# Order of weight loads and row reads ahead of the experts

## The edit

The last positions are waited for ahead of the gate and up loads of set 3. The down load of set 3 is put behind the reads of the rows of experts 1 to 3, and the loads of set 4 now also wait until the first of these reads has landed.

```diff
             sp.wait_ge(*PE.after("acc", "w_out21", NT - 1))
+            sp.wait_ge(*DVE.after("pos", NT - 1))
             load_up(sp, 3, 3, gu_in[3])
-            load_down(sp, 3, 3, dn_in[3])
             sp.wait_ge(scattered, 16 * 2 * NT)
             for e in range(1, X_BUFS + 1):
                 sp.dma_start(xe[:, e % X_BUFS, :], expert_rows(x_rows, expert_of(e))).then_inc(xe_in[e % X_BUFS], 16)
+            load_down(sp, 3, 3, dn_in[3])
+            sp.wait_ge(xe_in[1], 16)
             sp.wait_ge(*PE.after("xT", 0, 1))
             load_up(sp, 4, 4, gu_in[4])
             load_down(sp, 4, 4, dn_in[4])
```

## What the kernel has to compute

```python
g_sel = jnp.argmax(hf @ w_r1 + b_r1, axis=-1)          # group of a token
e_prob = jax.nn.softmax(e_logits, axis=-1)             # of the 4 experts of that group
top_p, top_i = lax.top_k(e_prob, EXPERT_TOPK)          # 2 of them
...
hid = silu(einsum('nd,edf->nef', hf, w_gate)) * einsum('nd,edf->nef', hf, w_up)
hid = hid * combine[..., None]
out = einsum('nef,efd->nd', hid, w_down)               # D = 1024, F = 256, 16 experts
```

## Where the time went without the edit

| what | us |
|---|---|
| time, median of 3 runs | 1362.96 |
| lowest to highest | 1361.05 to 1363.81 |
| the profiled execution's own time | 1363.94 |
| span of its trace | 1362.1 |
| TensorE busy | 1289.9 (95%) |
| VectorE busy | 640.1 (47%) |
| ScalarE busy | 625.7 (46%) |
| GpSimd busy | 416.9 (31%) |

### Profiler output for the unedited kernel

One profiled execution on the slowest core, in us unless ns is written; L12 is line 12 of the kernel. 1 busy time (PEld: TensorE's weight loads), 2 busy tenths in 40 slices (PEclk: granted clock), 3 DMA queues, 4 the chain that ended last, 5 costly groups with the idle time before them and its releaser, 6 DMA issues.

```text
span 1362.1 us, 16946 instructions
## 1 busy us (share of the span) xinstructions
PE 1289.9 (95%) x6321; PEld 998.1 (73%) x6321; DVE 640.1 (47%) x1408; ACT 625.7 (46%) x1099; POOL 416.9 (31%) x211
## 2 busy tenths in 40 slices
PE   6999989989989999999999998999999999899997
PEld 5798666467768777775887886888787788677674
DVE  3365353643320135236898444213532333777776
ACT  5444534343552547445333544323443224577772
POOL 4273232024664331232532222443303441200003
PEclk9999989999999999999999999999999999899999
DMA  5233433123445231221332111342106450899955
GB/s 169 75 106 107 122 111 117 43 95 115 146 112 172 76 88 37 63 77 47 109 100 70 47 47 55 116 154 77 55 1 216 148 220 3 331 404 412 421 192 203
DMA packets 76462, 179.13 MB, mean 132 GB/s; under 512 B 11201, under 2 KB 22775, under 8 KB 69719
## 3 DMA queue, kind: packets, MB, share of 16 engines
q1 hardware_dynamic: 68672, 164.96, 35.7%
q0 software_dynamic: 2592, 8.40, 1.7%
q10 hardware_dynamic: 5110, 4.62, 1.2%
HBM read 152.79 MB, written 25.17 MB: 131 GB/s over the span
## 4 chain that ended last, share of the span: by engine, by line
PE 71%; DVE 7%; issue 3%; ACT 3%; POOL 1%; DMA 1%; DVEq 0%; ACTq 0%; POOLq 0%
PE ps L1067 18%; PE ps L1068 17%; PE ps L1069 17%; PE ps L1607 4%; PE ps L1473 1%; PE ps L1456 1%; PE ps L1591 1%; PE ps L1233 1%; DVE work L2792 1%; PE ps L1429 1%; DVE best L2790 1%; PE ps L1501 1%; PE ps L1463 1%; POOL yg L1019 1%; PE ps L1521 1%
## 5 line engine op out<-in xcount | busy, mean ns | idle before, releaser
L934 POOL TENSOR_TENSOR w_lo<-raw,w_hi 128x1024 fp32r<-128x1024 f32 (+1 forms) x158 | 378.2, 2407 | 728.0 <-ACT w_hi L1834 720.3
L1067 PE MATMUL ps<-w_hi,act_hi 128*128 128x512 f32 (+1 forms) x560 | 234.6, 419 | 5.2 <-DVE probT_m L3231 2.3
L1834 ACT ACTIVATE w_hi<-raw 128x1024 fp32r<-128x1024 f32 (+1 forms) x158 | 160.2, 1033 | 157.5 <-PE ps L1069 145.5
L1068 PE MATMUL ps<-w_lo,act_hi 128*128 128x512 f32 (+1 forms) x560 | 220.5, 394 | 0.0
L1069 PE MATMUL ps<-w_hi,act_lo 128*128 128x512 f32 (+1 forms) x560 | 219.7, 392 | 0.0
L1067 PEld LDWEIGHTS ps<-w_hi,act_hi 128*128 128x128 f32 (+1 forms) x560 | 105.1, 188 | 43.0 <-issue 12.4
L1067 PE MATMUL ps<-w_hi,mix_hi 128*128 128x512 f32 x320 | 131.6, 411 | 3.2 <-DVE mix_lo L2561 1.8
L1069 PE MATMUL ps<-w_hi,mix_lo 128*128 128x512 f32 x320 | 126.3, 395 | 0.0
L1068 PE MATMUL ps<-w_lo,mix_hi 128*128 128x512 f32 x320 | 126.3, 395 | 0.0
L1069 PEld LDWEIGHTS ps<-w_hi,act_lo 128*128 128x128 f32 (+1 forms) x560 | 104.8, 187 | 25.1
L1068 PEld LDWEIGHTS ps<-w_lo,act_hi 128*128 128x128 f32 (+1 forms) x560 | 104.9, 187 | 24.5 <-issue 1.8
(11 more groups left out here) (479 smaller groups left out, 2106.6 us busy)
## 6 DMA issues: line engine op xcount, KB each, us to landing
raw<-in_w_in SPq DMA_DIRECT2D x92, 512.0 KB, 3.6
gu<-in_w_gate SPq DMA_DIRECT2D x16, 1024.0 KB, 7.6
gu<-in_w_up SPq DMA_DIRECT2D x16, 1024.0 KB, 9.8
dn<-in_w_down SPq DMA_DIRECT2D x16, 1024.0 KB, 9.9
x_rows<-zeros SPq DMA_DIRECT2D x16, 512.0 KB, 5.2
raw<-in_w_out SPq DMA_DIRECT2D x16, 512.0 KB, 4.3
raw<-in_w_mem_kv SPq DMA_DIRECT2D x16, 512.0 KB, 3.8
xe<-x_rows SPq DMA_DIRECT2D x15, 512.0 KB, 10.5
```

The lines of the kernel that those rows point to most:

```text
L934: pool.tensor_tensor(lo[:, 0:a], raw[:, g % RAW_SLOTS, 0:a], hi[:, 0:a].bitcast(F32), ALU.subtract).then_inc(*POOL.done(("w_lo", g)))
L1067: pe.matmul(dst, l_hi, r_hi, start=start, stop=False, skip_group_check=skip)
L1068: pe.matmul(dst, l_hi, r_lo, start=False, stop=False, skip_group_check=skip)
L1834: nc.scalar.activation(split_slot(g)[0][:, 0:a], raw[:, g % RAW_SLOTS, 0:a], ACTF.Copy).then_inc(*ACT.done(("w_hi", g)))
```

## On the chip

The kernel needs nearly the same time, 0.49% more.

The changed kernel is slower: 1370.01 us in the median of four runs (1369.49 to 1370.36), beside 1362.86 us for the kernel before (four runs, one more than in the table above), a ratio of 1.0049 with a 95% interval from 1.0035 to 1.0063, which is 4.8 to 8.6 us. The profiled execution took 1369.49 us, its span is 1367.7 us.

The account below looks back on a forecast made before the run. It took the end to be set by a memory chain: positions, last scatter, first row read, TensorE's transposes. Landing +2.2 us and set 4 held back -0.2 us gave +2.0 us on 1362.96: 1365.0 us, range 1362.2 to 1367.8.

Parts of the forecast that it names:

- the path: Positions, last scatter landing (4.05 us), row read (4.05 us), transposes, then 10.01 us per expert: changes reach the end one to one.
- the kind of the loss: At the last scatters: 2 MB of gate and up weights moved beside them delay the last landing, about 2.2 us.
- the size of that term: Delay of the last scatter's landing: 5.0 us of weight transfer less some 2.8 us of room, about +2.2 us.
- the room: Spare DMA bandwidth in 1172 to 1180.5 us: about a third of 8.5 us, some 2.8 us.
- the gain: At the first row read: putting set 4 behind its landing saves perhaps 0.2 us.

## Review

### Why the prediction was wrong

**What set the result.** The change made the kernel 7.15 us slower (1362.86 to 1370.01) because 2 MB of expert weights, which used to be issued in the idle time before the positions, now run beside the last four scatters of token rows, and the row read of the second expert, without which TensorE cannot go on, hangs on the landing of the last of these. It landed in 10.03 us instead of 4.05. With the wait for the positions alone taken out again it landed in 4.1 us and the kernel took 1363.27 us (ratio to before 1.0005, 0.9992 to 1.0017); with 1 MB beside the scatters 8.06 us and 1367.59 us, with 3 MB 12.29 us and 1372.29 us. With the loads put behind the row reads altogether, later than in the change but beside no scatter, it took 1363.00 us.

**Right: the path.** The prediction said that the chain positions, last scatter, row read, transposes sets the end and that a delay in it is passed on one to one, since TensorE then repeats a fixed step of 10.01 us per expert. The step was 10.01 us again, and the transposes, which began 5.10 us later at the second expert, were still 4.89 us late some experts on. (The rows read are those of the second expert, not of the first, as the prediction has it; the first expert's are gathered by TensorE.)

**Right: the kind of the loss.** It forecast that the gate and up weights would share the DMA engines with the last scatters and push the last landing back.

**Wrong: the size of that term.** The step that failed is the room taken off the transfer. The prediction took 5.0 us of transfer for the 2 MB and subtracted 2.8 us of room said to lie in the stretch of the scatters, which left 2.2 us and a forecast of 1365.0 us; the landing moved by 5.98 us. The room was read from a slice of 8.05 us (1176.9 to 1184.9 us, 263 GB/s of 421; the third taken from that is nearer 3/8, or 3.2 us), which holds the last scatters, the wait for the last landing, and the first part of the row reads. Room after the last scatter is of no use to it. At a grain of half a microsecond the scatters alone move 360 GB/s from 1174.5 to 1180 us, of 421 reached later, so the room was (421 - 360) x 5.5 us = 0.34 MB, or 0.8 us. That makes 5.0 - 0.8 = 4.2 us. Of the remaining 1.8 us, the traces place about 0.9 us at the start of the collision: the first 16 load packets, as many as there are DMA engines, took 1.25 us each, where those of 1176 to 1178 us took 0.31 us. The scatters were slow to get going there: from the issue of the first of the four the engines needed 1.8 us to reach 401 GB/s in the kernel before, and 3.2 us to reach 369 GB/s in the changed one. The rest stays open. The single megabyte points to a price for the start too: it cost 4.0 us, each further one 2.0 and 2.3, and its packets took 0.51 us each in 1176 to 1178 us.

**Wrong and small: the gain.** The 0.2 us that was to come from holding set 4 back until the first rows have landed did not come; the row read took 4.07 us with set 4 held back and 4.05 us with set 4 queued behind it. So the weights queued behind the read in the same queue had not slowed it by anything these two traces show.

**Not the cause.** The later loads: with down of set 3 behind the row reads and set 4 behind the landing of the first, but gate and up early, the kernel took 1363.27 us. Nor the clock of TensorE: it was idle 6.08 us before the transposes instead of 1.63, and its granted clock fell to 0.50 of full speed, the lower level of 1.2 GHz, in 1188 to 1192 us, but from the transposes of the second expert to those of the third it took 9.30 us (1189.84 to 1199.14), against 9.49 before (1184.74 to 1194.23), where it also ran at the lower level for a while (0.50 in 1189 to 1190 us). Of the 7.15 us, the traces place 5.98 in the landing; the rest, about 1 us, is within the interval of the timing (4.8 to 8.6 us), and no run here separates it.

**How the two queues share.** In 1176 to 1178 us of the changed kernel the loads had 71 packets with 0.58 MB and the scatters 67 packets with 0.27 MB. The Trainium skill, page "DMA: Bandwidth & Descriptors", section "Queues, rings and completion order", says that each DMA engine goes round-robin between the queues it has work for, one packet at a time. The trace agrees in this stretch on the turns: nearly equal packets, and so two thirds of the bytes to the queue with the larger ones. A packet of that section of the Trainium skill is a group of descriptors, typically some 9 to 17; what the profile counts is here a piece of 8 KB or 4 KB, and whether the two are the same no run shows. The kernel with a single load beside the scatters decides nothing on it: for 2 us the loads had 60 packets and the scatters none, but whether the scatters' queue had packets ready for the engines then, the trace does not show.

The trace of the kernel before already held a warning that the prediction did not use: its third and fourth scatters, issued at 1160.03 and 1161.30 us just as set 3 was loaded, needed 11.2 and 13.6 us to land, where the first, alone, needed 3.5. Nothing waited for them then. The issue lines of its DMA views around the first, the third and the fourth (count, median us to landing):

```profile
x_rows<-xs_ffn,pos POOLq DMA_INDIRECT x1, 3.5
x_rows<-xs_ffn,pos POOLq DMA_INDIRECT x1, 11.2
x_rows<-xs_ffn,pos POOLq DMA_INDIRECT x1, 13.6
```

### What to carry to other kernels

A load that must not delay a transfer belongs where nothing hangs on the DMA engines, in the idle time ahead of it or behind it, and a wait that only moves it later can move it into the one stretch where it hurts. Before bulk loads are put beside a transfer on the critical path, look up how long the same kind of transfer took elsewhere in the trace with loads beside it, one by one and not by the median. Room on the DMA engines counts only up to the landing that is waited for, so it is read at a grain finer than that transfer.

### What the runs showed of the hardware

A scatter of 512 KB by GpSimd's queue does not always share with a load that starts between it and the one before; at the start of the collision it can stand still. With one load of 1 MB beside the last scatters their queue moved no byte from 1176 to 1178 us, 0.12 MB in the next 2 us and, with the load through, 0.84 MB in the 2 us after that. While it stood, the load alone kept the engines 95% busy with 246 GB/s, where the traffic of the expert stage reaches 421: its packets of 8 KB took 0.51 us each, where load packets that shared the engines with scatters in the changed kernel took 0.31 us. So the busy share does not tell the rate. The kernel before shows the same around its third and fourth scatter: in its DMA view of 1162 to 1164 us the loads have 0.57 MB and the scatters' queue 16 packets of next to nothing (a packet's whole time counts where it starts, so a share can pass 100%).

```profile
q1 hardware_dynamic: 69, 0.57, 102.2%
q0 software_dynamic: 16, 0.00, 0.3%
```

In the changed kernel, with two loads, no such stretch is seen: from 1174 to 1176 us the loads have 36 packets and the scatters 43. Why the scatters wait in the one case and not in the other, and why the load is no faster while they do, no run here tells.
